# A fused decoder layer on 8 cores: a quarter of x is loaded later, one value unit changes place, one head pair changes host

## The chip, the cores and the metric

The kernel runs on the 8 cores of one Trainium2 chip (trn2), each core on a part of the tokens, with no traffic between cores. The metric is device time in microseconds (us) of the slowest core. A profile gives for each core a span, from its first to its last instruction; the time of the same execution is a little longer.

## What is computed

One decoder layer for x of 512 tokens by 2048 features, all in float32. The mixing part is this (cut from the reference):

```python
def hybrid_mixer(a, w_in, sinks, gain_a, gain_b, gain_c, w_out):
    proj = a @ w_in                                   # a = rmsnorm(x, norm_mix), 2048 -> 6144
    qa, ka, va, qb, kb, vb, qc, kc, vc = jnp.split(proj, offsets, axis=-1)
    oa = sliding_window_sink_attn(qa, ka, va, sinks)  # 8 heads, window 128, 2 kv heads
    ob = moba_attn(qb, kb, vb)                        # 8 heads, causal over 512 tokens here
    oc = dilated_mixture_attn(qc, kc, vc)             # 16 heads, strided windows
    y = concatenate([rmsnorm(oa, gain_a), rmsnorm(ob, gain_b), rmsnorm(oc, gain_c)])
    return y @ w_out

h = h + hybrid_mixer(rmsnorm(h, norm_mix), ...)
h = h + memory_cross_attn(rmsnorm(h, norm_xattn), rmsnorm(mem, norm_mem), ...)  # 256 memory rows
h = h + swiglu(rmsnorm(h, norm_ffn), w_gate, w_up, w_down)                      # width 5632
out = rmsnorm(h, norm_final)
```

## The kernel before, in words

Each core owns 64 tokens (`OWN`), for which it computes queries, outputs and the feed-forward part. Keys and values it computes itself for all 512 tokens. `token_order` puts the tokens of a core in an order of its own: its 64 tokens first, then the keys that it can see, then the rest. Sliding-window heads (A) use the first 256 of this order, the dilated heads (C) the first 384, the block-sparse heads (B) all 512 (`mixer_keys`).

**Units.** The weights come in units of 1 MB (128 partitions x 2048 float32), in the order of `PLAN`, which `make_plan` writes out by hand. A unit is named ("v", group, i), ("k", n), ("q", group, i) and so on; below, v C0 i is `("v", V_C0, i)`, k 0 is `("k", 0)`, q A i is `("q", Q_A, i)`. TensorE walks the plan, four quarters t to a unit, one piece of work per quarter. PLAN begins v C0 0 to 3, v A, k 0, q A 0 to 3, v B 0 to 3, q B 0 to 3, k 4 to 7. The other engines have their steps written against the same plan. `RING` gives each unit one of 24 slots of SBUF and, as its second number, the unit count (`w_used`) that SyncE (SP) awaits before it issues the load. x arrives in the last four slots (`X_RAW`, 20 to 23), which join the ring when it is no longer needed; `SLOT_FREE` says from when.

**Precision.** Key and value units are multiplied in three products of reduced-precision float32 (fp32r): `product` issues hi*hi, hi*lo and lo*hi, on lines 928 to 930. So each such unit is split: ScalarE (ACT) copies it to hi (line 488 whole, line 469 by quarter for the units in `PARTED`), VectorE (DVE) subtracts to get lo (lines 686 and 682). x gets the same treatment tile by tile, with the gain of the norm multiplied in (ACT line 473, `tile_of_hi`; DVE line 673, `tile_of_lo`), into `a_hi` (slots 0 to 3) and `a_lo` (slots 4 to 7). x and the first units are loaded interleaved, in small pieces: `X_PIECES` cuts the 16 tiles of x, `X_BEFORE` says ahead of which part of a weight unit each piece stands.

**Norm.** The scale of the norm is applied late, to queries, keys and values. ACT squares x in place (`square_x`, line 493), DVE adds the four quarters (`add_squares`, line 691) and sums them into `x_squares` (line 840, semaphore `x_summed`). TensorE sums over partitions after q A 0, quarter 3 (lines 1156 and 1158), ACT and DVE take root and reciprocal.

**GpSimd (POOL)** adds hi and lo of the own 64 tokens into `own` (line 435), scales the C0 values (line 442), and places queries (line 452).

**Attention.** Head pair n is attended in the shadow of a key or value unit, its host (`HOST`): scores after quarter 0, transposed probabilities (`turn`) after quarter 2, the product with the values (`mix`) after quarter 3. DVE does `softmax(n)` and `output(n)`, ACT `attend(n)`. Pairs 0, 1 and 2 are hosted by v B 1, 2 and 3, pair 3 by k 4.

Of the kernel before, what the change touches and what calls it, by code (L numbers as in the profile page):

```python
# [29 lines left out]
HALF = 256  # L30
UNIT = 2048
# [74 lines left out]
HOST = {AT["v", V_B, n + 1]: n for n in range(FIRST_B - 1)}  # L106
HOST[AT["k", FIRST_B]] = FIRST_B - 1
# [31 lines left out]

X_RAW = SLOTS - 4  # L140
SLOT_FREE += [0] * (X_RAW - RING0) + [AT["q", Q_A, 1] + 1] * 4

# [37 lines left out]
PARTED = [u for u in SPLITS if u in QUARTERED] + SPLITS[SOLO + 1:]  # L180
# [36 lines left out]
def build(nc, x_own, x_keys, rows, mem, stream, gains, final_gain, sinks, bias_table, identity, pairs, out):  # L217
    with ExitStack() as ctx:
# [56 lines left out]
        def tiles(ap, n=OWN):  # L275
            return ap.rearrange("p (k n) -> p k n", n=n)

        a_hi, a_lo, x_raw = ([tile_in(named, first, k, SEQ) for k in range(KT)]
                             for named, first in ((slot_r, A_HI), (slot_r, A_LO), (slot_raw, X_RAW)))

# [3 lines left out]
        x_quarter = [kept(X_RAW + i, 0, 4, SEQ) for i in range(4)]  # L284
        hi_quarter, lo_quarter = ([slot_r[first + i][:, :].rearrange("p (k n) -> p k n", n=SEQ) for i in range(4)]
                                  for first in (A_HI, A_LO))
# [69 lines left out]
        x_squared, x_summed = sem("x_squared"), sem("x_summed")  # L356
        a_hi_done, a_lo_done, own_ready = sem("a_hi_done"), sem("a_lo_done"), sem("own_ready")
# [37 lines left out]
        def _(sp):  # L395
            for u in range(UNITS):
# [3 lines left out]
                if u == AT["v", V_B, 0] + 1:  # L400
# [9 lines left out]
                if used:  # L410
                    sp.wait_ge(w_used, used)
                if u in QUARTERED:
# [15 lines left out]
        def _(pool):  # L428
# [4 lines left out]
            for i in range(4):  # L433
                pool.wait_ge(a_lo_done, 4 * i + 4)
                nc.gpsimd.tensor_tensor(own[:, 4 * i:4 * i + 4, :], hi_quarter[i][:, :, :OWN].bitcast(F32),
                                        lo_quarter[i][:, :, :OWN].bitcast(F32), ALU.add).then_inc(own_ready, 1)

# [18 lines left out]
        def _(act):  # L456
            def quarter_of_hi(u, t):
                if u in QUARTERED:
                    act.wait_ge(quarter_sem(u, t), 16)
                else:  # L460
                    slot, _, turn = RING[u]
                    act.wait_ge(w_landed[slot], 16 * turn)

                    n = split_at(u)
                    if t < 3:
                        act.wait_ge(quarter_used, 3 * (n - SOLO - 1) + t + 1)
                    else:
                        act.wait_ge(w_used, SPLITS[n - 1] + 1)
# [21 lines left out]
            def square_x(i):  # L490
                act.wait_ge(a_lo_done, 4 * i + 4)
                at = slot_raw[X_RAW + i][:, :]
                nc.scalar.activation(at, at, ACT.Square).then_inc(x_squared, 1)

# [61 lines left out]
            for v, step in enumerate(PLAN):  # L556
                kind = step[0]
                if step == ("v", V_C1, 3):
# [7 lines left out]
                if step == ("q", Q_A, 0):  # L566
                    act.wait_ge(norm_summed, 1)
                    nc.scalar.activation(rstd_key[:, :], ps[:, 6, :], ACT.Sqrt, bias=eps, scale=1.0 / D_MODEL)
                    root(N_KEY, rstd_col[:, :KEY_BLOCKS], ps[:, 7, 3 * P:3 * P + KEY_BLOCKS], D_MODEL)
# [6 lines left out]
                if step == ("v", V_B, 0):  # L576
# [86 lines left out]
        def _(dve):  # L663
# [7 lines left out]
            def tile_of_lo(k):  # L671
                dve.wait_ge(a_hi_done, k + 1)
                nc.vector.scalar_tensor_tensor(a_lo[k], x_raw[k], gain[:, G_MIX + k:G_MIX + k + 1],
                                               a_hi[k].bitcast(F32), ALU.mult, ALU.subtract).then_inc(a_lo_done, 1)
# [13 lines left out]
            def add_squares(i):  # L688
                dve.wait_ge(x_squared, i + 1)
                at = slot_raw[X_RAW][:, :]  # L690
                settle(nc.vector.tensor_tensor(at, at, slot_raw[X_RAW + i][:, :], ALU.add))

# [105 lines left out]
            for v, step in enumerate(PLAN):  # L798
# [12 lines left out]
                if step == ("v", V_B, 0):  # L811
# [4 lines left out]
                if step == ("v", V_C1, 3):  # L816
# [13 lines left out]
                if step == ("v", V_C0, 1):  # L830
                    add_squares(1)
                if step == ("v", V_C0, 3):
                    add_squares(2)
                if step == ("v", V_A, 0):
# [3 lines left out]
                    add_squares(3)  # L838
                    by_key = slot_raw[X_RAW][:, :].rearrange("p (k n) -> p n k", n=SEQ)
                    nc.vector.reduce_sum(x_squares[:, :], by_key, AX_X).then_inc(x_summed, 1)  # L840
                if step == ("v", V_B, 0):
                    keys(0)
                    scale_queries(Q_A)
                if v in HOST and HOST[v] < FIRST_C1:
# [79 lines left out]
        def _(pe):  # L924
# [142 lines left out]
            def part(v, step, t):  # L1067
# [60 lines left out]
            def after(v, step, t):  # L1128
# [13 lines left out]
                if v in HOST:  # L1142
# [223 lines left out]
```

## Time and profile before

| | |
|---|---|
| median of 3 runs | 768.72 us (767.96 to 770.18) |
| the profiled execution, its own time | 769.25 us |
| its span on the slowest core, core 5 | 767.5 us |
| spans of the eight cores | 756.8 to 767.5 us |
| TensorE busy (core 5) | 653.6 us, 85% |
| VectorE, ScalarE, GpSimd busy | 175.5, 155.3, 18.4 us |
| read from HBM by core 5 | 228.76 MB, 299 GB/s over the span |

The view of the chain that ended last goes back from the last instruction to what released it, step by step. Busy shares are means over the whole span, and stages differ, so the stages are read from tables by stretch. MB and GB/s of the tables are decimal (one unit is 1.05 MB there). "idle before" in a timeline is how long the engine stood still ahead of an instruction, with what ended it.

### The profile page before, as it was taken

The numbers are of one execution on the slowest core, as the hardware profiler recorded it, in microseconds if no ns is written. First come the engines' busy times: TensorE is split into PE (matmuls) and PEld (weight loads), VectorE is DVE, ScalarE is ACT, GpSimd is POOL, SyncE is SP. The second block draws the span as 40 slices with busy tenths as digits, with TensorE's granted clock in tenths as the row PEclk, the third lists the DMA queues.
The fourth block names the chain that finished last, engine by engine and source line by source line (L and its number), as shares of the span: only waits on it lengthen the run. The fifth ranks groups of instructions, "written<-read, shape, count | busy, mean of one in ns | idle before, by whom it ended". The sixth has DMA issues, their size and how long they took to land.

```text
span 767.5 us, 8109 instructions; the slowest of 8 cores (756.8 to 767.5 us)
## 1 busy us (share of the span) xinstructions
PE 653.6 (85%) x3462; PEld 389.9 (51%) x3462; DVE 175.5 (23%) x287; ACT 155.3 (20%) x235; POOL 18.4 (2%) x46
## 2 busy tenths in 40 slices
PE   7799999999999999999999999667666665766666
PEld 6587877777998776886953333111111111212311
DVE  2576322332445332464421000000000000000001
ACT  3672332231324111454432000000000000000001
POOL 0001200000000000000000000000000000000000
PEclk9999999999999999999999999999999999999999
DMA  7999987335448699999999999999999999999995
GB/s 159 298 332 327 333 313 242 129 124 219 163 172 332 229 315 306 323 333 317 338 345 345 338 330 340 346 336 351 327 342 343 341 336 342 345 340 338 336 345 209
DMA packets 37476, 229.82 MB, mean 299 GB/s; under 512 B 4416, under 2 KB 6208, under 8 KB 11712
## 3 DMA queue, kind: packets, MB, share of 16 engines
q1 hardware_dynamic: 34416, 222.18, 85.2%
q10 hardware_dynamic: 3024, 7.12, 3.1%
q8 instruction: 27, 0.44, 0.2%
q14 instruction: 9, 0.07, 0.0%
HBM read 228.76 MB, written 0.52 MB: 299 GB/s over the span
## 4 chain that ended last, share of the span: by engine, by line
PE 55%; DMA 41%; SPq 2%; ACT 1%; DVE 0%; issue 0%; ACTq 0%
DMA slot_raw<-stream 41%; PE ps L928 12%; PE ps L930 11%; PE ps L929 11%; PE ps L1057 6%; PE ps L1076 5%; PE ps L1063 5%; PE ps L947 1%; PE ps L934 1%; SPq L390 1%; SPq L418 1%; PE ps L967 1%; PE ps L1000 0%; PE ps L1192 0%; PE ps L974 0%
## 5 line engine op out<-in xcount | busy, mean ns | idle before, releaser
L1076 PE MATMUL ps<-slot_raw,own 128*64 128x512 f32 x640 | 152.2, 613 | 51.0 <-DMA slot_raw<-stream 50.8
L928 PE MATMUL ps<-slot 128*128 128x512 f32 (+2 forms) x480 | 180.4, 376 | 8.4 <-DVE slot L682 8.3
L930 PE MATMUL ps<-slot 128*128 128x512 f32 (+2 forms) x480 | 170.7, 356 | 0.0
L929 PE MATMUL ps<-slot 128*128 128x512 f32 (+2 forms) x480 | 170.5, 355 | 0.0
L1076 PEld LDWEIGHTS ps<-slot_raw,own 128*64 128x64 f32 x640 | 42.8, 140 | 158.8 <-DMA slot_raw<-stream 84.2
L1057 PE MATMUL ps<-slot_raw,bias 128*64 128x512 f32 x352 | 85.0, 607 | 36.3 <-DMA slot_raw<-stream 36.3
L928 PEld LDWEIGHTS ps<-slot 128*128 128x128 f32 x480 | 90.9, 189 | 27.9 <-DVE slot L682 10.3
L929 PEld LDWEIGHTS ps<-slot 128*128 128x128 f32 x480 | 91.0, 190 | 11.3 <-issue 1.0
L930 PEld LDWEIGHTS ps<-slot 128*128 128x128 f32 x480 | 90.8, 189 | 10.6
L912 DVE SCALAR_TENSOR_TENSOR pT<-ps,small,probs 128x512 f32<-128x512 f32 (+1 forms) x6 | 4.2, 707 | 312.8 <-PE ps L1076 263.8
L1057 PEld LDWEIGHTS ps<-slot_raw,bias 128*64 128x64 f32 x352 | 22.9, 136 | 93.9 <-DMA slot_raw<-stream 57.2
L1063 PE MATMUL ps<-slot_raw,own 128*64 128x256 f32 x448 | 51.3, 381 | 9.2 <-DMA slot_raw<-stream 9.2
L682 DVE TENSOR_TENSOR slot<-slot_raw,slot 128x512 fp32r<-128x512 f32 x60 | 41.2, 694 | 43.6 <-ACT slot L469 43.6
L469 ACT ACTIVATE slot<-slot_raw 128x512 fp32r<-128x512 f32 x60 | 37.6, 630 | 47.6 <-PE ps L930 38.7
L686 DVE TENSOR_TENSOR slot<-slot_raw,slot 128x2048 fp32r<-128x2048 f32 x19 | 43.6, 2294 | 8.1 <-ACT slot L488 8.1
L1063 PEld LDWEIGHTS ps<-slot_raw,own 128*64 128x64 f32 x448 | 31.3, 137 | 27.2 <-DMA slot_raw<-stream 10.0
L488 ACT ACTIVATE slot<-slot_raw 128x2048 fp32r<-128x2048 f32 x19 | 36.4, 1915 | 42.6 <-PE ps L930 33.8
L643 ACT ACTIVATE probs<-ps,small 128x512 f32<-128x512 f32 (+1 forms) x6 | 3.9, 654 | 185.0 <-PE ps L1076 152.0
L650 ACT ACTIVATE bias<-ps 128x512 f32<-128x512 f32 (+1 forms) x6 | 3.4, 562 | 126.7 <-PE ps L934 126.7
L1057 PE MATMUL ps<-slot_raw,own 128*64 128x512 f32 x128 | 28.3, 595 | 0.0
L531 ACT ACTIVATE probs<-probs,small 128x384 f32<-128x384 f32 (+2 forms) x16 | 9.8, 615 | 49.9 <-DVE small L728 49.9
L1057 PEld LDWEIGHTS ps<-slot_raw,own 128*64 128x64 f32 x128 | 8.8, 137 | 17.1 <-issue 17.1
(132 smaller groups left out, 287.8 us busy)
## 6 DMA issues: line engine op xcount, KB each, us to landing
slot_raw<-stream SPq DMA_DIRECT2D x199, 1024.0 KB, 29.7
slot_raw<-stream SPq DMA_DIRECT2D x16, 256.0 KB, 12.4
slot_raw<-x_keys SPq DMA_DIRECT2D x7, 512.0 KB, 14.8
slot_raw<-stream SPq DMA_DIRECT2D x6, 512.0 KB, 16.5
slot_raw<-rows ACTq DMA_DIRECT2D x2, 1024.0 KB, 12.4
bias<-bias_table ACTq DMA_DIRECT2D x8, 192.0 KB, 4.5
bias<-bias_table ACTq DMA_DIRECT2D x4, 256.0 KB, 3.6
slot_raw<-mem SPq DMA_DIRECT2D x2, 512.0 KB, 11.0
```

What stands on the lines that cost most here:

```text
L390: sp.dma_start(x_quarter[first // 4][:, at, :], x_keys[first // 4][:, at, :]).then_inc(x_landed[i], 16)
L469: nc.scalar.activation(hi_part(u)[:, quarter(t)], ring(u)[:, quarter(t)], ACT.Copy).then_inc(quarter_hi, 1)
L488: nc.scalar.activation(hi_part(u), ring(u), ACT.Copy).then_inc(w_hi_done, 1)
L531: nc.scalar.activation(probs[:, :w], probs[:, :w], ACT.Exp, bias=neg_max[s][:, 0:1], accum_out=row_sum[s][:, 0:1]).then_inc(exp_done, 1)
L682: nc.vector.tensor_tensor(ring_lo(u)[:, quarter(t)], ring(u)[:, quarter(t)], hi_part(u)[:, quarter(t)].bitcast(F32), ALU.subtract).then_in ...
L686: nc.vector.tensor_tensor(ring_lo(u), ring(u), hi_part(u).bitcast(F32), ALU.subtract).then_inc(w_lo_done, 1)
L928: mm(dst, l_hi, r_hi, start=start, stop=False)
L929: mm(dst, l_hi, r_lo, start=False, stop=False)
L930: return mm(dst, l_lo, r_hi, start=False, stop=stop)
L1057: return mm(ps[half_of(t % 2), 2 + t // 2, :], stationary, ring(v)[:, quarter(t)], start=start, stop=stop)
L1063: last = mm(ps[half_of(half), bank, :HALF], own[:, k, :], ring(v)[:, at:at + HALF], start=k == 0, stop=k == KT - 1)
L1076: return mm(ps[half_of(t % 2), bank, :], own[:, k, :], ring(v)[:, quarter(t)], start=k == 0, stop=k == KT - 1)
```

## The change

Tokens 384 to 511 of the core's order (the last 128 columns of x) are no longer loaded with the first 384. They come in four loads of 256 KB (`x_last`) behind k 0. GpSimd multiplies them by the gain, ACT and DVE split them, in the step of k 0. v B 0 stands ahead of q A 0 to 3 and is now split by quarters (it joins `PARTED`). The sum of squares is done in two parts. Pairs 0 and 1 are hosted by v B 2 and 3; pair 2 is scored after q B 0, quarter 0, turned after q B 3, quarter 0, and mixed after q B 3, quarter 3. The four slots of x are free for the ring after v B 0 and `x_summed`, before after q A 1.

```diff
+SEEN = 384
+REST = SEQ - SEEN
-    plan = [("v", V_C0, i) for i in range(4)] + [("v", V_A, 0), ("k", 0)] + [("q", Q_A, i) for i in range(4)]
-    plan += [("v", V_B, i) for i in range(4)] + [("q", Q_B, i) for i in range(4)]
+    plan = [("v", V_C0, i) for i in range(4)] + [("v", V_A, 0), ("k", 0), ("v", V_B, 0)] + [("q", Q_A, i) for i in range(4)]
+    plan += [("v", V_B, i) for i in range(1, 4)] + [("q", Q_B, i) for i in range(4)]
...
-HOST = {AT["v", V_B, n + 1]: n for n in range(FIRST_B - 1)}
-HOST[AT["k", FIRST_B]] = FIRST_B - 1
+RUN = AT["q", Q_B, 0]
+HOST = {AT["v", V_B, 2]: 0, AT["v", V_B, 3]: 1, RUN: 2, AT["k", FIRST_B]: 3}
...
-SLOT_FREE += [0] * (X_RAW - RING0) + [AT["q", Q_A, 1] + 1] * 4
+SLOT_FREE += [0] * (X_RAW - RING0) + [AT["v", V_B, 0] + 1] * 4
...
+                if u == AT["v", V_B, 0]:
+                    for i in range(4):
+                        sp.dma_start(x_rest[i], x_last[i]).then_inc(rest_landed[i], 16)
...
+                if slot >= X_RAW and used == SLOT_FREE[slot]:
+
+                    sp.wait_ge(x_summed, 1)
...
+            for i in range(4):
+                pool.wait_ge(rest_landed[i], 16)
+                nc.gpsimd.tensor_tensor(scaled_quarter[i][:, :, SEEN:], x_rest[i],
+                                        gain[:, G_MIX + 4 * i:G_MIX + 4 * i + 4].unsqueeze(2).broadcast_to([P, 4, REST]),
+                                        ALU.mult).then_inc(rest_scaled, 1)
...
-                nc.scalar.activation(a_hi[k], x_raw[k], ACT.Copy, scale=gain[:, G_MIX + k:G_MIX + k + 1])\
+                nc.scalar.activation(a_hi[k][:, :SEEN], x_raw[k], ACT.Copy, scale=gain[:, G_MIX + k:G_MIX + k + 1])\
...
+                if step == ("k", 0):
+                    for i in range(4):
+                        split_rest(i)
+                        split_hi(split_beside(v), range(i, i + 1))
+                    for i in range(4):
+                        square_rest(i)
...
+                if step == ("k", 0):
+                    for i in range(4):
+                        dve.wait_ge(rest_hi, i + 1)
+                        nc.vector.tensor_tensor(lo_quarter[i][:, :, SEEN:], scaled_quarter[i][:, :, SEEN:],
+                                                hi_quarter[i][:, :, SEEN:].bitcast(F32), ALU.subtract).then_inc(rest_lo, 1)
+                        split_lo(split_beside(v), range(i, i + 1))
+                    add_squares(3, slice(4 * SEEN), x_squared)
+                    sum_squares(slice(4 * SEEN), slice(0, SEEN))
+                    for i in range(1, 4):
+                        add_squares(i, slice(4 * SEEN, UNIT), rest_squared)
+                    sum_squares(slice(4 * SEEN, UNIT), slice(SEEN, SEQ)).then_inc(x_summed, 1)
...
+                    if group == V_B:
+                        pe.wait_ge(rest_lo, step[2] + 1)
...
-                    if t == 2:
+                    if t == 2 and v != RUN:
                         turn(n)
-                    if t == 3 and n < FIRST_C1:
+                    if t == 3 and v != RUN and n < FIRST_C1:
                         mix(n)
+                if v == RUN + 3 and t == 0:
+                    turn(HOST[RUN])
+                if v == RUN + 3 and t == 3:
+                    mix(HOST[RUN])
```

SyncE's queue, at the start of the program. Before (slots 20 to 23 hold x, slots 12 and up the weight units):

```order
L390 DMA slot20_raw<-x_keys 128x512
L418 DMA slot12_raw<-stream 128x512
L390 DMA slot20_raw<-x_keys 128x512
L418 DMA slot12_raw<-stream 128x512
L390 DMA slot20_raw<-x_keys 128x1024
L418 DMA slot12_raw<-stream 128x512 x2
```

With the change, the same place:

```order
L397 DMA slot20_raw<-x_keys 128x384
L431 DMA slot12_raw<-stream 128x512
L397 DMA slot20_raw<-x_keys 128x384
L431 DMA slot12_raw<-stream 128x512
L397 DMA slot20_raw<-x_keys 128x768
L431 DMA slot12_raw<-stream 128x512 x2
```

With the change, SyncE's queue behind k 0 (slot 17):

```order
L433 DMA slot17_raw<-stream 128x2048
L409 DMA slot20_raw<-x_last 128x512
L409 DMA slot21_raw<-x_last 128x512
L409 DMA slot22_raw<-x_last 128x512
L409 DMA slot23_raw<-x_last 128x512
L433 DMA slot18_raw<-stream 128x2048
L433 DMA slot19_raw<-stream 128x2048
```

Every load of x ahead of k 0 is a quarter smaller, and the four new loads stand between k 0 and v B 0 (slot 18).

VectorE around k 0, before (slot 17 is k 0; L691 and L840 are the sum of squares, L686 of slot 14 the split of v B 0):

```order
L686 TENSOR_TENSOR slot17<-slot17_raw,slot11 128x2048
L709 TENSOR_SCALAR slot9_raw<-ps 128x512
L837 COPY chunk<-ps 128x256
L691 TENSOR_TENSOR slot20_raw<-slot20_raw,slot23_raw 128x2048
L840 TENSOR_REDUCE probs<-slot20_raw 128x512
L686 TENSOR_TENSOR slot14<-slot14_raw,slot10 128x2048
```

With the change:

```order
L888 COPY chunk<-ps 128x256
L859 TENSOR_TENSOR slot4<-slot4_raw,slot0 128x4x128
L717 TENSOR_TENSOR slot18<-slot18_raw,slot10 128x512
...
L859 TENSOR_TENSOR slot7<-slot7_raw,slot3 128x4x128
L717 TENSOR_TENSOR slot18<-slot18_raw,slot10 128x512
L726 TENSOR_TENSOR slot20_raw<-slot20_raw,slot23_raw 128x1536
L731 TENSOR_REDUCE probs<-slot20_raw 128x384
L726 TENSOR_TENSOR slot20_raw<-slot20_raw,slot21_raw 128x512
L726 TENSOR_TENSOR slot20_raw<-slot20_raw,slot22_raw 128x512
L726 TENSOR_TENSOR slot20_raw<-slot20_raw,slot23_raw 128x512
L731 TENSOR_REDUCE probs<-slot20_raw 128x128
```

Four pairs of short subtractions (the rest of x, a quarter of v B 0) now stand ahead of the sum of squares, which has six instructions in place of two here.

## Rows read from the trace of the kernel before

**Rows 1.** Spans and mean granted clock of three of the eight cores:

```profile
core 0: 758.4 us, clock 0.995
core 3: 764.2 us, clock 0.992
core 5: 767.5 us, clock 0.989
```

**Rows 2.** Stretches of core 5: us, busy of each engine, PEclk, DMA share, GB/s:

```profile
20.00:40.00 20.00, 15.60 (x62) 12.10 (x61) 11.11 (x17) 13.50 (x19) 2.35 (x2) 0.91 0.98 303
40.00:60.00 20.00, 20.00 (x120) 17.82 (x118) 16.10 (x18) 12.84 (x16) 1.12 (x1) 1.00 1.00 326
240.00:260.00 20.00, 19.87 (x118) 15.75 (x118) 10.53 (x20) 8.53 (x10) 0.47 (x2) 1.00 0.51 174
260.00:280.00 20.00, 20.00 (x103) 12.72 (x99) 4.90 (x9) 3.12 (x4) 0.46 (x2) 1.00 0.97 335
...
450.00:500.00 50.00, 43.44 (x200) 13.50 (x196) 0.75 (x1) 1.29 (x2) 0.00 (x0) 1.00 1.00 339
```

**Rows 3.** TensorE's timeline on core 5, start, us, what, idle before:

```profile
34.71 0.79 PE L928 MATMUL ps<-slot 128*128 128x512 f32 x1 [3.62 <-DVE slot L682]
...
37.44 0.59 PE L928 MATMUL ps<-slot 128*128 128x512 f32 x1
...
52.65 0.28 PE L928 MATMUL ps<-slot 128*128 128x256 f32 x1
...
64.46 1.95 PE L1063 MATMUL ps<-slot_raw,own 128*64 128x256 f32 x16
66.34 1.13 PE L1156 MATMUL ps<-probs,ones 128*128 128x512 f32 x2
```

**Rows 4.** TensorE's timeline on core 0, the first product of v A:

```profile
41.85 0.28 PE L928 MATMUL ps<-slot 128*128 128x256 f32 x1
```

**Rows 5.** ScalarE's timeline on core 5 (L473 a tile of x, L469 a quarter of weights, L488 v B 0):

```profile
12.00 0.73 ACT L473 ACTIVATE slot<-slot_raw,gain 128x512 fp32r<-128x512 f32 x1 [0.70 <-DMA slot_raw<-x_keys]
...
18.97 0.73 ACT L473 ACTIVATE slot<-slot_raw,gain 128x512 fp32r<-128x512 f32 x1 [1.27 <-DMA slot_raw<-x_keys]
21.23 0.63 ACT L469 ACTIVATE slot<-slot_raw 128x512 fp32r<-128x512 f32 x1 [1.53 <-DMA slot_raw<-stream]
...
33.30 0.63 ACT L469 ACTIVATE slot<-slot_raw 128x512 fp32r<-128x512 f32 x1 [2.69 <-DMA slot_raw<-stream]
...
66.37 1.91 ACT L488 ACTIVATE slot<-slot_raw 128x2048 fp32r<-128x2048 f32 x1 [8.84 <-DMA slot_raw<-stream]
```

**Rows 6.** TensorE's timeline on core 3, around its longest early wait:

```profile
24.40 0.50 PE L928 MATMUL ps<-slot 128*128 128x512 f32 x1 [2.56 <-DVE slot L682]
...
25.25 0.63 PE L928 MATMUL ps<-slot 128*128 128x512 f32 x1
```

**Rows 7.** A group of VectorE on the page:

```profile
L682 DVE TENSOR_TENSOR slot<-slot_raw,slot 128x512 fp32r<-128x512 f32 x60 | 41.2, 694 | 43.6 <-ACT slot L469 43.6
```

**Rows 8.** VectorE's timeline on core 5 (L837 copies what v A left):

```profile
58.60 0.42 DVE L837 COPY chunk<-ps 128x256 f32<-128x256 f32 x1 [0.84 <-PE ps L930]
...
61.26 3.83 DVE L840 TENSOR_REDUCE probs<-slot_raw 128x512 f32<-128x2048 f32 x1
...
75.92 2.46 DVE L686 TENSOR_TENSOR slot<-slot_raw,slot 128x2048 fp32r<-128x2048 f32 x1 [2.02 <-ACT slot L488]
```

**Rows 9.** GpSimd's timeline on core 5:

```profile
46.36 1.12 POOL L435 TENSOR_TENSOR own<-slot 128x256 f32<-128x256 f32 x1 [7.29 <-DVE slot L673]
74.00 5.81 POOL L442 TENSOR_SCALAR slot_raw<-slot_raw,small 128x512 f32<-128x512 f32 x3 [26.52 <-DVE small L695]
```

**Rows 10.** TensorE's timeline on core 5, the scores of pair 1:

```profile
99.76 0.59 PE L947 MATMUL ps<-slot_raw,q_diag 128*128 128x256 f32 x2
```

**Rows 11.** VectorE's timeline on core 5, first and last of softmax(1):

```profile
100.48 0.48 DVE L726 CUSTOM_DVE_ANT_0 probs<-ps,bias,sink 128x256 f32<-128x256 f32 x1 [3.24 <-PE ps L947]
...
102.57 0.35 DVE L737 TENSOR_SCALAR probs<-probs,small 128x256 f32<-128x256 f32 x1
```

More of the change, by code:

```diff
@@ L214, in x_tiles, with build @@
     return 4 * split_at(u) if split_at(u) < 4 else None
-def build(nc, x_own, x_keys, rows, mem, stream, gains, final_gain, sinks, bias_table, identity, pairs, out):
+def build(nc, x_own, x_keys, x_last, rows, mem, stream, gains, final_gain, sinks, bias_table, identity, pairs, out):
     with ExitStack() as ctx:
@@ L276, in tiles @@
             return ap.rearrange("p (k n) -> p k n", n=n)
-        a_hi, a_lo, x_raw = ([tile_in(named, first, k, SEQ) for k in range(KT)]
-                             for named, first in ((slot_r, A_HI), (slot_r, A_LO), (slot_raw, X_RAW)))
+        a_hi, a_lo = ([tile_in(slot_r, first, k, SEQ) for k in range(KT)] for first in (A_HI, A_LO))
         mem_raw, mem_lo, mem_hi = ([named[MEM_SLOT[k // 4]][:, first + k % 4 * MEM_LEN:first + (k % 4 + 1) * MEM_LEN]
@@ L283, in build @@
                                    for named, first in ((slot_raw, 0), (slot_r, 0), (slot_r, UNIT // 2)))
[L284 to L286 removed]
+        x_quarter = [kept(X_RAW + i, 0, 4, SEEN) for i in range(4)]
+        x_rest = [kept(X_RAW + i, 4 * SEEN, 4, REST) for i in range(4)]
+        x_raw = [x_quarter[k // 4][:, k % 4, :] for k in range(KT)]
+        hi_quarter, lo_quarter, scaled_quarter = (
+            [named[first + i][:, :].rearrange("p (k n) -> p k n", n=SEQ) for i in range(4)]
+            for named, first in ((slot_r, A_HI), (slot_r, A_LO), (slot_raw, A_LO)))
         values_b = kept(VALUES_B, 0, 4, WIDE)
@@ L356, in build @@
         x_squared, x_summed = sem("x_squared"), sem("x_summed")
+        rest_landed = [sem(f"rest_landed{i}") for i in range(4)]
+        rest_scaled, rest_hi, rest_lo, rest_squared = sem("rest_scaled"), sem("rest_hi"), sem("rest_lo"), sem("rest_squared")
         a_hi_done, a_lo_done, own_ready = sem("a_hi_done"), sem("a_lo_done"), sem("own_ready")
@@ L565, in _ @@
                     square_x(step[2])
[L566 to L569, printed above, removed]
                 if step == ("v", V_B, 0):
@@ L575, in _ @@
                     copy_values(V_C0, AT["v", V_C0, 3])
-                if step == ("v", V_B, 0):
+                if step == ("q", Q_A, 0):
+                    act.wait_ge(norm_summed, 1)
+                    nc.scalar.activation(rstd_key[:, :], ps[:, 6, :], ACT.Sqrt, bias=eps, scale=1.0 / D_MODEL)
+                    root(N_KEY, rstd_col[:, :KEY_BLOCKS], ps[:, 7, 3 * P:3 * P + KEY_BLOCKS], D_MODEL)
+                if step == ("v", V_B, 1):
                     copy_values(V_A, None)
@@ L810, in _ @@
                     softmax(HOST[v])
-                if step == ("v", V_B, 0):
+                if step == ("v", V_B, 1):
                     dve.wait_ge(tables_landed, 48)
@@ L837, in _ @@
                     nc.vector.tensor_copy(chunk[:, :], ps[:, 3, :HALF]).then_inc(va_copied, 1)
[L838 to L841, printed above, removed]
+                if step == ("v", V_B, 1):
                     keys(0)
                     scale_queries(Q_A)
-                if v in HOST and HOST[v] < FIRST_C1:
+                if v == RUN + 3:
+                    output(HOST[RUN])
+                elif v in HOST and v != RUN and HOST[v] < FIRST_C1:
                     output(HOST[v])
@@ L1357 @@
     out = nc.dram_tensor("out", (P, 2 * WIDE), F32, kind="ExternalOutput").ap()
-    build(nc, t["x_own"], t["x_keys"].rearrange("i p (k n) -> i p k n", n=SEQ), t["rows"], t["mem"], t["stream"], t["gains"],
+    build(nc, t["x_own"], t["x_keys"].rearrange("i p (k n) -> i p k n", n=SEEN),
+          t["x_last"].rearrange("i p (k n) -> i p k n", n=REST), t["rows"], t["mem"], t["stream"], t["gains"],
           t["final_gain"], t["sinks"], t["bias_table"], t["identity"], t["pairs"], out)
```

50 lines of the change are left out of this document (32 added, 18 removed).

## The prediction
> **What bounds the kernel now.** I read the spans of the cores first. The slowest core, 5, needs 767.5 us, core 0 only 758.4 [rows 1], although every core has the same number of units. So the question is where core 5 loses nine microseconds. The table of stretches gives the frame [rows 2]. At its end the kernel is bound by transfers: from 450 to 500 us the DMA engines are busy all the time at 339 GB/s and TensorE stands still 6.6 of 50 us, and the chain of waits alternates there between loads and TensorE. Ahead of that TensorE is the bound: it is busy without a gap from 40 us on, while the DMA share falls to 0.51 at 240 to 260, because all slots are full and each load waits for TensorE to free one. From 260 on the share is 0.97 and more. The end is thus the moment at which the slots come free around 250 us plus the bytes that are left at a fixed rate; whatever TensorE wins ahead of 250 us should move the end with it.
>
> The one place where TensorE is not busy is the first 40 us, in v C0. On core 5 the first product of v A starts at 52.65 [rows 3], on core 0 at 41.85 [rows 4]: 10.8 us apart, which is more than the whole difference of their spans, 9.1. The largest piece of it is the row at 34.71: TensorE idle for 3.62 us ahead of v C0 2, for VectorE, which waited for ScalarE, which waited for the weights of that unit until 33.30 [rows 5]. The three form a chain with a transfer at its head. After the wait the products up to the one at 37.44 stand 0.43 us apart (the granted clock is 0.91 over this stretch [rows 2]); the 65 that follow to 52.65 take 14.78 us, 0.227 each. So seven products at half the clock cost 1.4 us more.
>
> **Smaller loads in front: -2.9 us on core 5.** Each tile of x ahead of k 0 shrinks from 262 to 197 KB, by 65.5 KB. In front of what lands at 33.30 stand 10 tiles of x and 10 quarters of weights, 5.24 MB; 655 KB of it go away. What is a byte worth? The landings say it [rows 5]: at 12.00 three pieces are in (0.79 MB), at 18.97 ten (2.62 MB), at 33.30 twenty. That is 263 GB/s, then 183 GB/s. Tiles 6 to 9 (262 KB) at 183 are 1.4 us, tiles 2 to 5 at 263 are 1.0 us, and the first two (131 KB) at the same 263 are 0.5 us. Sum 2.9 us. The rate at which the engines move bytes in all is higher, 303 GB/s [rows 2], as later loads are served beside the awaited one; by it the cut is worth 2.2 us. All of it at 183 would be 3.6. A cut worth nothing, if a shorter piece took as long as a longer one, is the lower bound. I take 2.9, since landings are what TensorE waits for.
>
> The Trainium skill (DMA: Bandwidth & Descriptors, Anatomy of one DMA — SWDGE (gpsimd) path) has a DMA cost about 2 us fixed plus its bytes at 436 GB/s. By that the ten cuts would be worth 1.5 us, as an estimate, and the sum would be smaller by half. These loads come from SyncE's queue, and the rows speak of a slower rate, so I keep 2.9.
>
> TensorE also reaches v C0 2 earlier. The wait ahead of v C0 1 ended with the landing at 21.23 [rows 5], which moves by the cuts of tiles 0 to 5, 1.5 us. So the idle time ahead of v C0 2 becomes about 3.6 - 2.9 + 1.5 = 2.2 us, and v C0 ends at 49.75. Does the half clock stay? Core 3 idles 2.56 us and then also works at 0.43 us per product [rows 6]. I keep the 1.4 us as they are.
>
> On cores like 0 there is little to win; they are far below the slowest. Core 3 (764.2 us) waits in the same place and gains too.
>
> **What is paid for it: nothing on the path, but a queue of short steps.** v A and k 0 use the first 256 columns and move as they are. v A ends then at 55.6 (58.5 before, [rows 8], the copy at 58.60 follows it), k 0 at 61.55 (64.46 before [rows 3]). Next comes v B 0, 48 products, 11.0 us, that need all 512 columns, then q A. Before, q A's 7 us lay between k 0 and v B 0; that cover is gone, so the rest must be ready:
> - Landing: v B 0 landed at 66.37 as the 15th MB [rows 5]. The rest ends the 10th MB. 5.24 MB at 326 GB/s [rows 2] are 16.1 us: landed at 50.3.
> - GpSimd, 4 products with the gain, not in the trace before. Two tensors of 256 take 1.12 us, one tensor of 512 takes 1.94 [rows 9]. I take 2 x 1.12 = 2.24, ends 1.9 and 4.5. Ready at 52.5, 54.8, 57.0, 59.3.
> - ScalarE: 4 copies of the rest and 4 of v B 0's quarters at 0.63 each [rows 5]. The quarter's half waits for v A, as both use slot 10. First pair at 56.3, fourth at 60.5.
> - VectorE: 8 subtractions of 0.69 [rows 7] behind the copy that follows v A. First pair at 57.6, fourth at 61.9. TensorE wants pair t at 61.55 + 2.7 t: 4 us to spare at the first, 7.8 at the last.
> - Sum of squares: an addition of 1536 and three of 512 (4.1 us at 0.69 per 512), reductions of 1536 and 512 (a quarter less than 3.83 and a quarter of it [rows 8], 3.8 us): `x_summed` at about 70. ScalarE's four squares of the rest end at 63. TensorE wants it after v B 0 and q A 0, at 61.55 + 11.0 + 1.9 [rows 3] = 74.4. Spare: 4.5 us.
>
> So each step is hidden, under k 0 and v B 0. GpSimd has nothing else queued until the root of the norm.
>
> **SyncE** now waits for `x_summed` and v B 0's end (72.6) ahead of five loads that could go after q A 0 and q A 1 before (66.4 to 70). The queue doesn't run dry: behind the landing at 66.37 some 4.7 MB are still to come (three units, the memory rows, x_own), 14 us at 326 GB/s. The units behind it, q B 0 and on, are used 40 us later. From unit 20 on the awaited counts are what they were.
>
> **Pair 2.** Same instructions, another place. From the scores to the turn TensorE has q B 0 to 2, 5.2 us. Softmax(1) was done 3.2 us after its scores began [rows 10, 11]. VectorE first copies B's values, 1.4 us; 4.6 against 5.2 is tight but enough. Nothing gained, nothing lost. The same holds for pairs 0 and 1, one unit later with all that they wait for.
>
> **The sum.** -2.9 us at the front of core 5. Does the end follow? Between cores 5 and 0 a lag of 10.8 at v A has become 9.1 at the end [rows 1, 3, 4]: 0.84 of it. Between 2.4 and 2.9; I take -2.7. The profiled execution took 769.25 us, so it gives 766.55; the median of the runs is 0.53 lower, which gives **766.0 us**. A measurement here can tell 0.3%, 2.3 us, so faster means below 766.4.
>
> **Rivals.**
> A. *The cut is worth less.* The awaited pieces come at the full rate once they are alone with less in front: 655 KB at the 339 GB/s of the end [rows 2] are 1.9 us, times 0.84 is 1.6: **767.1**. For it: many small loads in the stretch. Against: the landings at 183. The rule of the Trainium skill above would lead here as well (DMA: Bandwidth & Descriptors, 1.5 us). 0.22.
> B. *The stall closes so far that the clock stays up.* -2.9 - 1.4, times 0.84 to 1: -4, **764.7**. For it: landings could move by 3.6 and more. Against: rows 6, where 2.56 us were enough. 0.13.
> C. *Won in front, lost before the end*: another core is the slowest for its own reason, or the lag is made up anyway, as 1.7 of 10.8 us are; 0.4 us are left of the gain at most. **768.3**. Against: all cores follow their lag at v A. 0.12.
> D. *Slower: GpSimd is late.* The products with the gain run beside VectorE's subtractions. If each had to wait for one, 2.24 + 2.46 = 4.7 us each, the fourth piece is there at 69.1, its pair at 71.7, `x_summed` at 79.8, and TensorE waits 5.4 us for it: 769.25 - 2.7 + 5.4 = 771.9, less 0.53 is **771.4**. It decides from 3.4 us per product on (the spare of 4.5 us gone), and shows as slower from 4.6. Against: GpSimd's three scalings took 1.94 us each beside VectorE's split, which took 2.46 for 2048 elements, less than four times the 0.69 of 512 [rows 7 to 9]; a wait for a whole instruction is not to be seen. The Trainium skill (SBUF — State Buffer, Who interferes with whom) states that VectorE with two SBUF inputs and a reading GpSimd exclude each other for a whole instruction; by these two rows it does not bite. 0.05.
>
> **Chances.** The forecast has 0.48 (0.42 of it below 766.4). With B, faster is 0.55. Same: 0.06 of the forecast, A, most of C, 0.38. Slower: D and 0.02 of C, 0.07. The range takes in the bounds of the cut (0 to 3.6 us), B with its clock, A and C: 763.0 to 769.0.
>
> **What would show it.** Spans: core 5 (or whichever is last) lower by 2 to 4 us, cores 0, 2, 4, 6 within 1 us. First product of v A on the slowest core near 49.8; the idle time ahead of v C0 2 near 2.2 us, the half clock behind it. No idle row on TensorE between 50 and 110 us. GpSimd's new rows at 2.2 us. Wrong if v A starts late by less than 1.5 us of gain on the slowest core (A), if TensorE idles ahead of v B 0's quarters or of the norm sum (D), if v A starts 3 us earlier and the span does not (C), or if the turn of pair 2 waits.

## The result

The changed kernel took 762.19 us in the median of 4 runs (761.92 to 762.62), the kernel before 768.34 us beside it (4 runs). The ratio is 0.994, 95% interval 0.9917 to 0.9963: faster, clear of the noise. The forecast was 766.0 us, its range 763.0 to 769.0. The median lies 0.8 us below the range; the ratio, on the 768.72 us that were known, gives 764.1 us and lies in it. Repeats on two other chips gave 0.9967 (0.9954 to 0.9981) and 0.9946 (0.9925 to 0.9967). So the gain is 0.3 to 0.6%, 2.5 to 4.6 us. In some executions part of the chip runs at a lower clock and takes longer; these are left out of all times here. Direction and rough size were forecast; the reason was forecast in part only.

The view of the cores, changed kernel, us and granted clock. It answers to [rows 1]:

```profile
core 0: 760.1 us, clock 0.994
core 1: 757.8 us, clock 0.993
...
core 4: 760.5 us, clock 0.991
core 5: 757.5 us, clock 0.990
core 6: 756.3 us, clock 0.993
```

All eight cores lie within 4.2 us; before it was 10.7. The fastest has gained half a microsecond, the slowest seven. In this pair of profiles the change has cut off the tail of the eight; it has not made each core faster. Over more executions the mean of the eight spans falls too, by 1.0 and 2.4 us on the two other chips.

TensorE's timeline on core 4, the slowest now: all its idle rows in v C0, then the first product of v A, q A 0 and the norm sum. It answers to [rows 3]:

```profile
13.92 0.50 PE L978 MATMUL ps<-slot 128*128 128x512 f32 x1 [0.96 <-DVE slot L717]
26.94 0.50 PE L978 MATMUL ps<-slot 128*128 128x512 f32 x1 [0.39 <-DVE slot L717]
...
43.39 0.28 PE L978 MATMUL ps<-slot 128*128 128x256 f32 x1
...
66.11 1.95 PE L1113 MATMUL ps<-slot_raw,own 128*64 128x256 f32 x16
67.99 1.12 PE L1212 MATMUL ps<-probs,ones 128*128 128x512 f32 x2
```

v A starts at 43.39 on the latest core, against 52.65 before, and between 41.3 and 43.4 on all. The row at 26.94 is the first product of v C0 2 (72 products ahead of v A, as at 34.71 before): its idle time has shrunk from 3.62 us to 0.39, and the half clock behind it is gone, the products stand 0.23 us apart. Behind 43.39 no row of this core up to the norm sum carries idle time.

Stretches of the same core, columns as in [rows 2]:

```profile
240.00:260.00 20.00, 20.00 (x106) 14.59 (x105) 7.03 (x15) 3.82 (x6) 0.73 (x4) 1.00 0.69 215
260.00:280.00 20.00, 20.00 (x107) 14.18 (x107) 6.68 (x11) 3.88 (x6) 0.00 (x0) 1.00 0.98 326
450.00:500.00 50.00, 40.32 (x182) 12.04 (x178) 0.75 (x1) 1.28 (x2) 0.00 (x0) 1.00 1.00 336
```

The frame is the old one: slots full until 260, transfers the bound at the end. At 450 to 500 TensorE stands still 9.7 us here against 6.6 on core 5 before, but that says nothing of the change: over the eight cores it was 6.6 to 11.2 us before and is 7.9 to 12.2 now.

The new steps, on VectorE of core 4 (L859 the rest of x, L717 a quarter of v B 0, L726 and L731 the sum of squares), and GpSimd's four products:

```profile
45.61 2.70 DVE L721 TENSOR_TENSOR slot<-slot_raw,slot 128x2048 fp32r<-128x2048 f32 x1 [3.34 <-ACT slot L508]
...
49.34 0.42 DVE L888 COPY chunk<-ps 128x256 f32<-128x256 f32 x1 [0.43 <-PE ps L980]
49.68 0.68 DVE L859 TENSOR_TENSOR slot<-slot_raw,slot 128x512 fp32r<-128x512 f32 x1
50.28 0.69 DVE L717 TENSOR_TENSOR slot<-slot_raw,slot 128x512 fp32r<-128x512 f32 x1
...
53.90 0.68 DVE L717 TENSOR_TENSOR slot<-slot_raw,slot 128x512 fp32r<-128x512 f32 x1
54.50 1.75 DVE L726 TENSOR_TENSOR slot_raw<-slot_raw 128x1536 f32<-128x1536 f32 x1
...
61.31 1.08 DVE L731 TENSOR_REDUCE probs<-slot_raw 128x128 f32<-128x512 f32 x1
```

```profile
41.92 4.24 POOL L453 TENSOR_TENSOR slot_raw<-slot_raw,gain 128x512 f32<-128x512 f32 x4 [3.99 <-DMA slot_raw<-x_last]
```

`x_summed` comes at 62.39 and TensorE wants it at 67.99: 5.6 us to spare, where 4.5 were forecast. GpSimd's products took 1.06 us each on this core, not 2.24. VectorE's split of k 0 began beside the last of them and took 2.70 us instead of the 2.29 it takes with GpSimd idle, as on core 0:

```profile
44.43 2.29 DVE L721 TENSOR_TENSOR slot<-slot_raw,slot 128x2048 fp32r<-128x2048 f32 x1 [5.35 <-ACT slot L508]
```

On core 7 the split fell among the products. Their shortest, median and longest time in ns, and the split:

```profile
L453 POOL TENSOR_TENSOR slot_raw<-slot_raw,gain x4: 1034/1041/3112, 43.1 to 48.2; 128x512 f32<-128x512 f32 x4
```

```profile
45.03 2.29 DVE L721 TENSOR_TENSOR slot<-slot_raw,slot 128x2048 fp32r<-128x2048 f32 x1 [2.16 <-ACT slot L508]
```

One product took 3.11 us, 2.07 more than the median, nearly a whole split. On cores 2 and 5 one took 3.09 and 3.17. The split itself grew by 0.74 us at most (core 6), less than one product. So the two engines do hold each other up here, about as long as the instruction that is under way still runs. It stays cheap because the products are over before VectorE's eight short subtractions begin (46.2 against 49.7 us on core 4; on core 7 the last one ends as they begin).

### The profile page after: what moved, and what is told of

Read it like the earlier page. It is cut to its first block, busy times and chain, and to the rows that moved or that the text cites. A ratio compares the mean times of both kernels' runs of the same rounds, so it can differ in the third digit from the quotient of the medians.

```text
span 760.5 us, 8162 instructions; the slowest of 8 cores (756.3 to 760.5 us)
## 1 busy us (share of the span) xinstructions
PE 651.7 (86%) x3462; PEld 388.4 (51%) x3462; DVE 177.1 (23%) x298; ACT 155.9 (21%) x246; POOL 21.5 (3%) x50
## 4 chain that ended last, share of the span: by engine, by line
PE 59%; DMA 38%; SPq 1%; ACT 1%; DVE 0%; issue 0%; ACTq 0%
DMA slot_raw<-stream 38%; PE ps L978 12%; PE ps L980 11%; PE ps L979 11%; PE ps L1126 8%; PE ps L1107 7%; PE ps L1113 5%; PE ps L997 1%; PE ps L984 1%; PE ps L1017 1%; SPq L431 1%; SPq L397 0%; SPq L433 0%; PE ps L1050 0%; PE ps L1248 0%
## 5 line engine op out<-in xcount | busy, mean ns | idle before, releaser
L717 DVE TENSOR_TENSOR slot<-slot_raw,slot 128x512 fp32r<-128x512 f32 x64 | 43.6, 689 | 46.4 <-ACT slot L489 46.4
L489 ACT ACTIVATE slot<-slot_raw 128x512 fp32r<-128x512 f32 x64 | 40.0, 628 | 50.8 <-PE ps L980 39.7
L721 DVE TENSOR_TENSOR slot<-slot_raw,slot 128x2048 fp32r<-128x2048 f32 x18 | 42.0, 2332 | 10.0 <-ACT slot L508 10.0
L508 ACT ACTIVATE slot<-slot_raw 128x2048 fp32r<-128x2048 f32 x18 | 34.4, 1914 | 37.8 <-PE ps L980 29.2
```

The lines of the kernel that those rows point to most:

```text
L508: nc.scalar.activation(hi_part(u), ring(u), ACT.Copy).then_inc(w_hi_done, 1)
L717: nc.vector.tensor_tensor(ring_lo(u)[:, quarter(t)], ring(u)[:, quarter(t)], hi_part(u)[:, quarter(t)].bitcast(F32), ALU.subtract).then_in ...
L721: nc.vector.tensor_tensor(ring_lo(u), ring(u), hi_part(u).bitcast(F32), ALU.subtract).then_inc(w_lo_done, 1)
```

## The experiments

The time is the largest of eight spans, so two numbers are given beside the time: the mean over executions of the slowest core's span, and of the spread (slowest less fastest core).

| chip | kernel | executions | mean time | slowest core | spread |
|---|---|---|---|---|---|
| 11 | before | 15 | 766.4 | 764.4 | 8.9 |
| 11 | e0, before again | 7 | 766.5 | 764.4 | 8.6 |
| 11 | e1, rest of x in front | 8 | 764.6 | 762.8 | 5.4 |
| 11 | e2, rest ahead of v A | 10 | 763.6 | 761.7 | 5.6 |
| 11 | e3, v B 0 behind q A | 4 | 781.5 | 779.6 | 6.4 |
| 15 | before | 21 | 772.7 | 770.7 | 8.6 |
| 15 | changed | 12 | 770.1 | 768.3 | 5.2 |
| 15 | e4, pair 2 alone | 6 | 774.5 | 772.5 | 10.8 |
| 15 | e5, rest ahead of v C0 2 | 10 | 774.3 | 772.5 | 9.3 |
| 15 | e9, e1 with longer steps | 7 | 772.5 | 770.7 | 5.6 |
| 14 | before | 25 | 769.3 | 767.4 | 8.8 |
| 14 | changed | 7 | 765.4 | 763.5 | 5.3 |
| 14 | e10, before with rows of 10 KB | 11 | 767.0 | 764.9 | 6.3 |
| 14 | e11, changed with rows of 8 KB | 11 | 767.7 | 765.9 | 8.7 |
| 14 | e12, pieces in one stretch | 2 | 765.3 | 763.5 | 6.8 |

**The kernel before, again** (e0).

> The kernel before, unchanged, for a second profile and the spans of all cores. Theory (the bytes in front of v C0 2 starve one or several cores in every execution): ratio 1.000, 766 to 770 us, and again at least one core whose first product of v A starts later than 48 us. Rival (core 5 had an accident at its start, its queue was held for 3.2 and 4.2 us): the slowest core starts v A before 46 us and the span is near 763.

Ratio 1.000 (0.9975 to 1.0024). The theory asked for a core with v A past 48 us in every execution and the rival for none; v A's start is known for profiled executions only, so the spans of the 15 executions in the table's first row have to answer. The slowest core was core 1 four times, cores 3, 4 and 7 three times each, core 5 never. The profiled execution before had core 5 last. So neither was quite right: the lag belongs to no one core.

**All of x in front again** (e1).

```diff
-                if u == AT["v", V_B, 0]:
-                    for i in range(4):
-                        sp.dma_start(x_rest[i], x_last[i]).then_inc(rest_landed[i], 16)
...
                             load_x(sp, X_BEFORE[u, t])
+                            if t == 0:
+                                sp.dma_start(x_rest[u], x_last[u]).then_inc(rest_landed[u], 16)
```

> The changed kernel, but each of the four loads of the rest of x goes out beside the first piece of its quarter, so all of x is loaded in front again; order of units, splits and pair 2 stay as changed. Theory (the gain is the bytes in front): all of it is lost, 766 to 769 us, v A on the slowest core after 48 us, idle rows in v C0. Rival 1 (the gain is in the order of the units or the slots): 762. Rival 2 (accident at the start): 762 as well, v A near 43 on the slowest core.

Both missed. With the old bytes in front the time was 764.6, not 766 to 769, ratio 0.9981 (0.9955 to 1.0008), and the spread fell from 8.9 to 5.4 all the same. v A started at 44.9 at the latest. Fewer bytes are not what cuts off the tail; something else in the change does. The mean of the eight spans stayed where it was (0.1 us lower).

**The rest ahead of v A** (e2).

```diff
-                if u == AT["v", V_B, 0]:
+                if u == AT["v", V_A, 0]:
```

> The changed kernel with the four loads of the rest two units earlier, behind v C0 3 and ahead of v A. Theory (only what stands in front of v C0 counts): no loss, 761.5 to 763 us, v A near 43 us on the slowest core, as v A's weights were there some 6 us before they were needed. Rival (any byte in the first 40 us counts, since the starved core is behind everywhere): 763 to 765, with idle time at v A.

763.6 against 766.4, ratio 0.9972 (0.9954 to 0.999): in the rival's range, but not by idle time at v A, of which one core had 0.46 us. v A started at 42.6 in the mean, so v C0 was served as hoped; k 0 was then late on five of the eight cores, by up to 1.2 us. ScalarE's copy of k 0 waited on all eight for the landing of k 0's own weights, which stand behind the four loads now; in the changed kernel it waited for TensorE.

**v B 0 behind q A** (e3).

```diff
-    plan = [("v", V_C0, i) for i in range(4)] + [("v", V_A, 0), ("k", 0), ("v", V_B, 0)] + [("q", Q_A, i) for i in range(4)]
-    plan += [("v", V_B, i) for i in range(1, 4)] + [("q", Q_B, i) for i in range(4)]
+    plan = [("v", V_C0, i) for i in range(4)] + [("v", V_A, 0), ("k", 0)] + [("q", Q_A, i) for i in range(4)]
+    plan += [("v", V_B, i) for i in range(4)] + [("q", Q_B, i) for i in range(4)]
...
-                if u == AT["v", V_B, 0]:
+                if u == AT["k", 0] + 1:
```

> The changed kernel with v B 0 back behind the four q A; the loads of the rest stay behind k 0. Theory (v B 0 in front is only a cover for the late rest): on core 0 of the changed kernel x_summed came at 61.2 us, and TensorE would want it at about 55.6, so 5 to 6 us of idle time ahead of the norm sum on every core, 767 to 768.5 us. Rival (the sum is fast enough, the place of v B 0 is free): 762.

781.5 us, ratio 1.0206: the right sign, but 15 us above the kernel before, where 5 to 6 above the changed kernel were expected. Its slowest core in the profile, 1. TensorE's norm sum, then what ScalarE and VectorE waited for:

```profile
73.95 2.08 PE L1212 MATMUL ps<-probs,ones 128*128 128x512 f32 x2 [17.48 <-DVE probs L731]
```

```profile
61.37 0.63 ACT L489 ACTIVATE slot<-slot_raw 128x512 fp32r<-128x512 f32 x1 [13.69 <-DMA slot_raw<-stream]
```

```profile
62.03 0.69 DVE L717 TENSOR_TENSOR slot<-slot_raw,slot 128x512 fp32r<-128x512 f32 x1 [12.25 <-ACT slot L489]
...
72.87 1.02 DVE L731 TENSOR_REDUCE probs<-slot_raw 128x128 f32<-128x512 f32 x1
```

The sum of squares stands behind the quarters of v B 0 on VectorE. With the unit back in its old place its weights come four loads later, ScalarE waits for them until 61.37, and the sum behind it ends at 73.9, 11.5 us later than on core 4 of the changed kernel (62.4). TensorE wants it at 56.5, 11.5 us earlier than there (67.99). With the 5.6 us that were to spare, the two make the 17.4 us that TensorE idles in one piece: 5.9 for the lost cover, as expected, and 11.5 for the late sum. So v B 0 ahead of q A does two things: it covers the sum, and it brings forward the load that the sum is queued behind. I had not seen the second.

**The changed kernel again, on two more chips** (a1, a2), without an edit.

> The changed kernel, unchanged, on the chip of the kernels beside it. Theory (fewer bytes in front narrow the spread of the cores at v A, and the time is the largest of eight): 762 us, spread of the eight spans near 4 us in each execution, against some 9 us of the kernel before. Rival (the narrow spread of its first profile was chance): 764 to 766, one core now and then past 764.

> The changed kernel again, for comparison on the chip of the three kernels beside it. Expected: ratio 0.994 to 0.997, spread of the eight spans 4 to 5 us, mean span about 1 us below that of the kernel before.

The time of a1 fits neither expectation: chips 15 and 14 are slower throughout, the kernel before too (772.7 and 769.3 against 766.4 on chip 11). So only what ran on one chip is compared. The ratio of a2 came as expected, its spread of 5.3 just above, and the mean of its eight spans lies 2.4 us below that of the kernel before, not 1. Against the kernel before beside it the changed one gained 2.5 us (ratio 0.9967) and 3.9 us (0.9946), and both times its spread was 5.2 to 5.3 us against 8.6 to 8.8.

**Pair 2 alone** (e4): the kernel before with only the hosts moved, as in the diff of the change.

```diff
-HOST = {AT["v", V_B, n + 1]: n for n in range(FIRST_B - 1)}
-HOST[AT["k", FIRST_B]] = FIRST_B - 1
+RUN = AT["q", Q_B, 0]
+HOST = {AT["v", V_B, 2]: 0, AT["v", V_B, 3]: 1, RUN: 2, AT["k", FIRST_B]: 3}
...
+                if v == RUN + 3 and t == 0:
+                    turn(HOST[RUN])
+                if v == RUN + 3 and t == 3:
+                    mix(HOST[RUN])
```

> The kernel before with only the hosts moved: pairs 0 and 1 by v B 2 and 3, pair 2 over q B 0 to 3. Theory (free): ratio 1.000 within 0.003, no idle row at the turn of pair 2 (4.6 us of softmax against 5.2 us of q B). Rival (the run of query units has a tight chain): TensorE idle 0.5 to 2 us at the turn or the mix, all of it in the time.

Ratio 1.0027 (1.0003 to 1.0051) over six executions. TensorE shows no idle row at the turn or the mix. In the changed kernel, core 4, scores, turn and mix of pair 2 are these, each without idle time:

```profile
111.20 0.70 PE L997 MATMUL ps<-slot_raw,q_diag 128*128 128x256 f32 x2
111.83 5.40 PE L1113 MATMUL ps<-slot_raw,own 128*64 128x256 f32 x48
117.16 0.44 PE L984 MATMUL ps<-ident,probs 128*128 128x128 f32 x2
117.52 1.52 PE L1113 MATMUL ps<-slot_raw,own 128*64 128x256 f32 x12
118.87 0.40 PE L1017 MATMUL ps<-pT,v_a 128*64 128x64 f32 x8
```

The rival's wait is not there. Its front is the one of the kernel before, and the late core (5, 774.1 us in the profile) is late at v A already, 48.51. The same core then waits 2.13 us ahead of v B 0, and core 4 waits 1.28, for weights that land late; the kernel before has no such row in its profile, and the edit moves nothing ahead of that place. That the six executions are 0.3% slower is not explained; the mean span of all their cores is only 0.2 us above that of the kernel before.

**The rest ahead of v C0 2** (e5).

```diff
-                if u == AT["v", V_B, 0]:
+                if u == AT["v", V_C0, 2]:
```

> The changed kernel with the four loads of the rest ahead of v C0 2: the bytes ahead of v C0 2's first weights are the old 5.24 MB plus one half of the rest more, but the units 0 and 1 keep their short pieces. Theory (what counts is the bytes ahead of the unit awaited): idle time ahead of v C0 2 on most cores, mean v A start later than in e1, 764 to 767 us. Rival (the spread comes from the first ten loads): as fast as the changed kernel, 762.

774.3 against 772.7, ratio 1.0023 (1.0005 to 1.0041), and against 770.1 for the changed kernel on this chip. v A starts at 46.2 in the mean, against 42.5 there. Six of eight cores idle 2.7 to 3.4 us ahead of v C0 2, as on core 0:

```profile
30.20 0.50 PE L978 MATMUL ps<-slot 128*128 128x512 f32 x1 [3.42 <-DVE slot L717]
```

1.05 MB right ahead of the awaited unit cost these six cores 3.0 us in the mean, which gives 350 GB/s as an estimate; the other two idle 0.55 us and nothing there. So bytes ahead of v C0 2 do count, at about the rate at which the engines move them. The four loads are whole pieces of 256 KB, not the short slices of x_keys; what those cost per byte this run does not show.

**e1 with longer steps** (e9): one more instruction of 16 columns per tile of x on ScalarE and on VectorE.

```diff
+                nc.scalar.activation(pT[:, 16 * k:16 * k + 16], ones[:, :16], ACT.Copy)
...
+                nc.vector.tensor_copy(bias[:, 0, 16 * k:16 * k + 16], ones[:, :16])
```

> e1 (all of x in front) with one more short instruction of 16 columns on ScalarE and on VectorE per tile of x, results unused. The tile's two steps became shorter with the change (0.72 to 0.61 and 0.75 to 0.61 us); this gives more than that back. Theory 1 (in e1 the spread shrank because these two engines catch up faster behind a late transfer): spread of the spans and the time back at the kernel before, 766 to 767, mean span near 760 or above. Theory 2 (only the transfers count): as e1, 764.2 in the median.

On its chip it stands as the kernel before (ratio 0.9996, 0.9982 to 1.0009), where e1 had 0.9981 (0.9955 to 1.0008) on another; the intervals overlap. The mean of the eight spans is 1.4 us above that of the kernel before, in e1 it was 0.1 below, so work on these two engines does seem to lengthen v C0. But the spread stayed at 5.6 us, which speaks against the theory that shorter steps cut off the tail. It doesn't end it: the added instructions push the next one back by 0.10 us on ScalarE and 0.08 on VectorE, and the change had made the tile's step shorter by 0.11 and 0.14, so not all of it was given back.

**The rows of x in HBM** (e10, e11). One thing in the diff had no line of mine: x_keys is laid out anew. A row, one partition of one quarter, has 4 x 512 float32, 8 KB, before, and 4 x 384, 6 KB, now. The loads take 2 or 4 KB (1.5 or 3 KB) from each of 128 rows. e10 pads the rows of the kernel before to 10 KB, e11 those of the changed kernel back to 8 KB; the loads are the same. The edit of e11 (that of e10 is alike):

```diff
-        arrays["x_keys"] = by_tile[:, :, :, :SEEN].reshape(4, P, 4 * SEEN)
+        arrays["x_keys"] = np.pad(by_tile[:, :, :, :SEEN].reshape(4, P, 4 * SEEN), ((0, 0), (0, 0), (0, UNIT - 4 * SEEN)))
```

> The kernel before with the rows of x_keys in HBM 10 KB apart instead of 8 KB (padding that is never loaded); loads, sizes and order are unchanged. Theory L (the spread of the cores comes from rows of x a power of two apart, which the change made 6 KB in passing): spread down from 8.7 to 5.5 us, time 0.2% lower. Theory B (only the bytes in front count): as before, ratio 1.000, spread 8.7.

> The changed kernel with the rows of x_keys padded from 6 KB back to 8 KB apart. Theory L: spread up to 8 us or more and the time back half way, ratio 0.998. Theory B: as the changed kernel, ratio 0.994 to 0.997 and spread 4 to 5 us.

The spread follows theory L both ways. e10: ratio 0.9961 (0.9939 to 0.9982), spread 6.3. e11: 0.9978 (0.9954 to 1.0002), spread 8.7. By its time alone e11 can't be told from theory B, as the interval reaches into 0.994 to 0.997; by its spread it can. The padding may also move other arrays in HBM, which neither run sets apart. In its slowest core, 5, e11 has the late start and the late v A back, with the longest wait at the first product and only 0.37 us ahead of v C0 2. ScalarE's first tile, TensorE's first wait and v A, SyncE's fifth issue with the two behind it, and the stretch from 0 to 15 us:

```profile
8.21 0.61 ACT L493 ACTIVATE slot<-slot_raw,gain 128x384 fp32r<-128x384 f32 x1 [5.55 <-DMA gain<-gains]
```

```profile
13.00 0.79 PE L978 MATMUL ps<-slot 128*128 128x512 f32 x1 [5.19 <-DVE slot L717]
...
49.14 0.28 PE L978 MATMUL ps<-slot 128*128 128x256 f32 x1
```

```profile
2.55 2.86 SPq L397 DMA_DIRECT2D slot_raw<-x_keys  x1
5.45 4.35 SPq L431 DMA_DIRECT2D slot_raw<-stream  x2
```

```profile
0.00:15.00 15.00, 8.55 (x45) 7.98 (x46) 3.02 (x5) 5.02 (x8) 0.67 (x7) 0.90 0.78 144
```

The same stretch of core 5 in the changed kernel on the same chip:

```profile
0.00:15.00 15.00, 12.29 (x62) 10.87 (x63) 4.94 (x8) 6.91 (x12) 1.00 (x8) 1.00 0.83 221
```

144 against 221 GB/s, from rows 8 KB or 6 KB apart. Not every core is slowed: over the eight this stretch has 144 to 246 GB/s in e11 and 210 to 243 in the changed kernel on this chip; it has 143 to 263 in the kernel before and 226 to 247 in e10. The start of the first tile is another sign. What it waits for last is not x but the load of the gains, which ScalarE issues itself and which is laid out alike in all of them; so the loads beside those of x are held up too. In the four profiles with rows of 8 KB (before, e0, e4, e11) the first tile starts between 4.4 and 8.5 us over all cores, in the mean of a profile at 5.3 to 7.3; in the ten profiles with 6 or 10 KB at 3.4 to 5.0. The kernel before had core 5 at 8.52.

**Pieces in one stretch** (e12): every early piece, of weights too, laid out without gaps.

```diff
+        return w.reshape(P, 4 // count, count * WIDE).transpose(1, 0, 2).reshape(P, UNIT)
```

> The changed kernel with each early piece, of x and of the quartered and halved weight units, laid out in one stretch of HBM instead of slices of rows 6 or 8 KB long. Theory L: spread below that of the changed kernel, 0.1 to 0.3% faster than it. Theory B: the same time as the changed kernel.

In its profile v A starts at 40.2 to 41.2 on all cores, against 41.6 to 43.2 in the changed kernel beside it. On six of them v C0 has not one idle row, on cores 2 and 7 one of 0.42 and 0.50 us. Core 3:

```profile
40.17 0.28 PE L982 MATMUL ps<-slot 128*128 128x256 f32 x1
```

But the time rests on two executions, 765.3 in the mean, as the changed kernel (765.4). The front is 1.5 us better in the trace; that the time is, wasn't shown.

## Why the prediction was right, and where not

**Frame and end.** Right in the main. TensorE is the bound up to 260 us, the transfers behind it. Between the slowest cores of the two profiles 9.3 us were won at v A and 7.0 of them arrived, 0.76 where 0.84 was taken. It is no rule for every microsecond: the 1.5 us that e12 won at v A did not show in its two times.

**The slowest core.** The step "the question is where core 5 loses nine microseconds" missed. It reads one execution as if the core had a fault. The time is the largest of eight lags drawn anew each time, and what matters is how long their tail is. From means over the cores I would have expected 1.0 to 2.4 us; the largest of eight fell by 2.4 on one chip and 3.8 on another. Of core 5 itself the working left out a row: its first product came at 12.08 after 3.30 us of idle time, at 8.23 on core 0, so a third of the 10.8 us was there before v C0 had begun. That start is back in e11 and gone with rows of 6 or 10 KB.

**The term of -2.9 us.** The sum's main term was close to what came out, and for the wrong reason in a good part, by the best figures more than half. On chip 14 the two causes were set apart, by the slowest core's mean span: before 767.4; with everything of the change but rows of 8 KB 765.9, that is -1.5; with rows of 10 KB alone 764.9, that is -2.5; with both 763.5, that is -3.8 before rounding. The two add up, but the shares are rough: by the 95% intervals of the ratios the first is worth -0.2 to 3.5 us, the second 1.4 to 4.7. So the best figure for the fewer bytes is 1.5 us, together with the shorter steps and the moved units and pairs that go with them, near the 1.6 us of rival A; that it isn't nothing was not shown on this chip. The step that failed is "What is a byte worth? The landings say it": 183 and 263 GB/s were in part no price of bytes but the mark of the slow rows, which the change removes as well. With all the old bytes and rows of 10 KB (e10) the latest core starts v C0 2 at 28.53 instead of 34.71, with fewer bytes and rows of 8 KB (e11) at 32.69, with both at 26.90, in one profile each. A price of bytes is in e5, about 350 GB/s. The prediction's estimate from the rate of 436 GB/s in the Trainium skill (DMA: Bandwidth & Descriptors, Anatomy of one DMA — SWDGE (gpsimd) path) was 1.5 us for the cuts; the measured 1.5 has that size, though no run here shows that it is for that reason.

**The idle time and the clock.** Forecast: 2.2 us left ahead of v C0 2, half clock kept. Measured: 0.39 us left and no half clock, v A at 43.39 instead of 49.75. v C0 2 starts 7.8 us earlier (34.71 to 26.94) where the sum had 2.9, and from there to v A TensorE needs 1.5 us less (17.94 to 16.45), the 1.4 us that were kept as a loss. Here rival B, at 0.13, described the profile. The time doesn't single it out: the three ratios on the 768.72 us give 764.1, 764.6 and 766.2, with B's 764.7 and the forecast's 766.0 among them.

**The queue of short steps.** Right for what it named: no idle row ahead of v B 0's quarters or of the norm sum, spare 5.6 us. The price of GpSimd's product was too high by a factor of two, on the safe side. Rival D's time didn't come. But its mechanism was set aside by a mean: the three scalings of "1.94 us each" on core 5 before were these, shortest, median and longest in ns:

```profile
L442 POOL TENSOR_SCALAR slot_raw<-slot_raw,small x3: 1566/1569/2719, 74.0 to 77.1; 128x512 f32<-128x512 f32 x3
```

Two took 1.57 us, and the third, which began at 77.1 while VectorE's split ran until 78.4, took 2.72. So the wait for an instruction was there, once. In the changed kernel at most one product per core is stretched by most of a split, where rival D had all four, as only one long VectorE instruction falls among them. It can reach TensorE: on core 0 of a1 the split of k 0 began beside a product and took 2.83 us, 0.54 more than alone, and k 0 waited 1.12 us for it. This is the only row with idle time behind the start of v A on the 24 cores of the changed kernel's three profiles, looked at up to 130 us:

```profile
49.35 0.39 PE L978 MATMUL ps<-slot 128*128 128x256 f32 x1 [1.12 <-DVE slot L721]
```

**Pair 2.** Right in the trace: no wait. The 0.3% of e4 stays open.

**SyncE.** Nothing of the later release of x's slots shows in TensorE.

## What to carry to other kernels

Where the metric is the slowest of several cores, look at all cores of several executions before explaining one of them; an edit may be worth most by what it does to the spread. And read a mean together with the shortest and the longest, as one long instruction among short ones hides in it. Read a diff for what it does to layouts in HBM as well as for bytes: with loads that take short slices of many rows, 8 KB rows against 10 KB were worth about 2.5 us here, a megabyte less ahead of k 0 about 1.5, with intervals that overlap. When a step is moved, look at each in-order queue for what stands behind it, not only for what it needs.

## What the runs showed of the hardware that I had not expected

- Loads of 1.5 to 4 KB from each of 128 rows in HBM, eight cores at once, are slower and more uneven when the rows are 8 KB apart than at 6 or 10 KB: 144 to 246 against 210 to 243 GB/s over the cores in the first 15 us (e11 and the changed kernel), spread of the cores 8.7 against 5.3 us. The Trainium skill (DMA: Bandwidth & Descriptors, Latency and other measured facts) tells of HBM rows at large powers of two apart that lower the rate, and that padding by some KB restores it; its rows are megabytes apart, and no run here shows that it is the same mechanism.
- SyncE's own issues can be held for microseconds: on core 5 of e11 2.86 and 4.35 us for what takes 0.44 and 2.08 in the changed kernel. That it is the slow transfers in front that hold them fits the rates, but isn't shown.
- VectorE with two inputs in SBUF and GpSimd hold each other up: a product of 1.04 us took 3.1 us beside a split of 2.29, and the split took up to 0.83 us longer when it began beside a product (core 7 of a1, 3.12 us).
- GpSimd multiplied 128x512 with a broadcast gain in 1.04 us when alone, less than an addition of half the elements (1.12 us) and than its scaling by a column (1.55 us for 512 in the same profile).
